# Sample scores of a hybrid decoder step: column groups for four sequences, key buffers, own logits turned, row bias in the key phase

**Profile.** One profiled execution on the slowest core, in us unless ns is written; L12 is line 12 of the kernel. 1 busy time (PEld: TensorE's weight loads), 2 busy tenths in 40 slices (PEclk: granted clock), 3 DMA queues, 4 the chain that ended last, 5 costly groups with the idle time before them and its releaser, 6 DMA issues.

```text
span 1726.9 us, 32250 instructions
## 1 busy us (share of the span) xinstructions
PE 1686.6 (98%) x12511; PEld 1630.4 (94%) x12511; DVE 987.0 (57%) x1372; ACT 702.4 (41%) x1043; POOL 119.5 (7%) x217
## 2 busy tenths in 40 slices
PE   8999999999999998999999999999999999999997
PEld 7999999878799998999899999999999999999996
DVE  4457667655369995666764444444444444445545
ACT  4434434456453333333443433343334333434333
POOL 1012222312211100000000000000000000000000
PEclk9999999999999999999999999999999999999998
DMA  6579999877558876677588888876688888557661
GB/s 218 153 258 315 327 318 338 264 225 220 182 194 287 282 272 193 218 242 245 172 276 276 250 251 269 256 233 226 220 274 251 253 265 261 176 170 238 204 186 55
DMA packets 204398, 410.75 MB, mean 238 GB/s; under 512 B 11900, under 2 KB 105366, under 8 KB 200096
## 3 DMA queue, kind: packets, MB, share of 16 engines
q1 hardware_dynamic: 178384, 254.41, 45.8%
q10 hardware_dynamic: 7488, 91.33, 16.4%
q0 software_dynamic: 18448, 63.93, 11.2%
HBM read 403.47 MB, written 94.92 MB: 289 GB/s over the span
## 4 chain that ended last, share of the span: by engine, by line
PE 94%; DVE 3%; ACT 2%; issue 1%; DMA 0%; SPq 0%; ACTq 0%; DVEq 0%
PE bank L1409 91%; PE bank L1412 3%; DVE U L1323 0%; DMA xs_s<-in_x_sample_dram 0%; ACT SP L712 0%; DVE wlo L986 0%; DVE U L1316 0%; ACT PT L732 0%; ACT whi L637 0%; ACT FT L662 0%; DVE RS L1342 0%; DVE PV L1213 0%; DVE PV L1204 0%; DVE VST L1201 0%; DVE SP L1058 0%
## 5 line engine op out<-in xcount | busy, mean ns | idle before, releaser
L986 DVE TENSOR_TENSOR wlo<-raw,whi 128x1024 fp32r<-128x1024 f32 x473 | 576.9, 1224 | 614.5 <-ACT whi L637 613.7
L637 ACT ACTIVATE whi<-raw 128x1024 fp32r<-128x1024 f32 x473 | 499.6, 1060 | 805.1 <-PE bank L1409 649.5
L1409 PE MATMUL bank<-X1H,whi 128*128 128x288 f32 x1408 | 417.0, 296 | 1.8 <-DVE X1L L1330 1.6
L1409 PE MATMUL bank<-X1L,whi 128*128 128x288 f32 x1408 | 415.4, 295 | 0.0
L1409 PE MATMUL bank<-X1H,wlo 128*128 128x288 f32 x1408 | 414.0, 294 | 0.0
L1409 PE MATMUL bank<-XH,whi 128*128 128x288 f32 x1248 | 380.3, 305 | 0.7 <-issue 0.6
L1409 PE MATMUL bank<-XL,whi 128*128 128x288 f32 x1248 | 369.4, 296 | 0.0
L1409 PE MATMUL bank<-XH,wlo 128*128 128x288 f32 x1248 | 368.2, 295 | 0.0
L1409 PEld LDWEIGHTS bank<-X1H,whi 128*128 128x128 f32 x1408 | 263.7, 187 | 2.5 <-issue 2.0
L1409 PEld LDWEIGHTS bank<-X1H,wlo 128*128 128x128 f32 x1408 | 265.2, 188 | 0.0
L1409 PEld LDWEIGHTS bank<-X1L,whi 128*128 128x128 f32 x1408 | 264.2, 188 | 0.0
(11 more groups left out here) (253 smaller groups left out, 1582.0 us busy)
## 6 DMA issues: line engine op xcount, KB each, us to landing
raw<-in_w_ffn_in_dram SPq DMA_DIRECT2D x176, 512.0 KB, 4.7
raw<-in_w_in_dram SPq DMA_DIRECT2D x156, 512.0 KB, 5.5
out_dram<-in_cache_b_dram ACTq DMA_DIRECT2D x28, 2336.0 KB, 11.3
raw<-in_w_ffn_out_dram SPq DMA_DIRECT2D x88, 512.0 KB, 4.4
KST<-in_cache_b_dram POOLq DMA_DIRECT2D x32, 512.0 KB, 4.9
QST<-tok_scratch POOLq DMA_DIRECT2D x32, 512.0 KB, 6.9
VST<-in_cache_b_dram POOLq DMA_DIRECT2D x16, 1024.0 KB, 7.1
raw<-in_w_out_dram SPq DMA_DIRECT2D x32, 512.0 KB, 5.1
```

What stands on the lines that cost most here:

```text
L637: nc.scalar.activation(whi[s][:, :], raw[s][:, :], ACT.Copy).then_inc(hi_done, 1)
L986: nc.vector.tensor_tensor(wlo[s][:, :], raw[s][:, :], whi[s][:, :].bitcast(F32), ALU.subtract).then_inc(lo_done, 1)
L1409: return nc.tensor.matmul(out, lhsT, rhs, start=start, stop=stop, **kw)
```

**Timings so far.**

| what | us |
|---|---|
| median of three runs | 1732.72 |
| the profiled execution's own time | 1728.97 |
| its span | 1726.9 |
| TensorE busy in the span | 1686.6 (98%) |
| VectorE, ScalarE, GpSimd busy | 987.0, 702.4, 119.5 |
| share of TensorE in the chain that ended last | 94% |
| ScalarE's copy of 512 columns of turned keys | 0.60 |
| the last of the 32 units ends | 322.2 |
| GpSimd's loads and copies for the row bias (410.2 to 420.2) | 10.0 |
| DMA, mean over the span | 238 GB/s |

**Computes.**

```python
def window_attention_step(q, k, v, cache, rel_bias, sink):          # mixer A, cache (8, 128, 2, 2, 64)
    kv_all = jnp.concatenate([cache, jnp.stack([k, v], axis=2)], axis=1)
    bias = rel_bias_for(rel_bias, dist, 0, A_Q_HEADS).reshape(A_KV_HEADS, A_GROUP, t, lc + t)
    s = jnp.einsum('btkgd,bckd->bkgtc', q, kv_all[:, :, 0]) * SCALE + bias
...
def dilated_attention_step(q, k, v, cache, win, dil, rel_bias, h0): # mixer B, three groups
    kvg = jnp.take(kv_all, jnp.maximum(idx, 0), axis=1)
    s = jnp.einsum('bthd,btjhd->bhtj', q, kvg[:, :, :, 0]) * SCALE + bias[:, None, :]
```

**Patch.**

- Row bias: the tables are loaded and built on GpSimd right after the last unit, the products stand before the last chunk of the key phase (banks 0 and 1 instead of 6 and 7), and VectorE adds them there.
- Cached keys: ten tiles of four turns (eight of B, two of A with four sequences each) instead of eight of six; three PSUM banks in turn, seven SBUF buffers for B and one for A instead of two; the first four tiles stand among the last prompt couples. Two of the key loads are issued earlier, in gate 1.
- Cached logits: four sequences at once, in the order head pair, then sequence, so that neighbours write different groups of 32 output rows (column groups of TensorE). A's queries lie on both halves of the partitions.
- Own logits: keys as weights (32 columns), all queries (256 columns) moving, three groups into three groups of rows of bank 7; ScalarE copies them and two turns bring them back.
- Eight copies of the B2 cache move from this stage into the first pass of the second feed-forward product.

```diff
@@ ScalarE
-            act.wait_ge(pt_used, 40)
-            load_keys(K1[:, 0:2, :], 2, 4, ck_in[2])
-            load_keys(K1[:, 2:6, :], 4, 8, ck_in[3])
-            for b in range(DB):
-                if b >= 2:
-                    copy_b2(14 + b)
-                act.wait_ge(kts_pe, b + 1)
-                if b >= 2:
-                    act.wait_ge(kts_used, b - 1)
-                kt, b0 = KTS[b % 2], 4 + 2 * (b % 2)
-                nc.scalar.activation(kt[:, 0, :], bank[b0][:, 0:512], ACT.Copy)
-                nc.scalar.activation(kt[0:64, 1, 0:256], bank[b0 + 1][0:64, 0:256], ACT.Copy).then_inc(kts_ready, 1)
+            for q, (kind, b) in enumerate(KEY_TILES):
+                act.wait_ge(kts_pe, q + 1)
+                dst = KTB[b % 7][:, :] if kind == "b" else KTA[:, 4 * b:4 * b + 4, :].rearrange("p b k -> p (b k)")
+                nc.scalar.activation(dst, bank[4 + q % 3][:, 0:512], ACT.Copy).then_inc(kts_ready, 1)
+                if q == 3:
+                    act.wait_ge(own_pe, 1)
+                    nc.scalar.activation(OWN[:, :], bank[7][0:96, 0:2 * P], ACT.Copy).then_inc(own_ready, 1)
@@ ScalarE, feed-forward, second product
+                    if half == 0 and k % 11 in (1, 8):
+                        copy_b2(16 + 2 * (k // 11) + (k % 11) // 8)
@@ TensorE, key phase
             keys_a(2)
+            pe.wait_ge(samp_in, 64)
+            pe.wait_ge(relt_done, 20)
+            for g in range(BG):
+                mm(bank[0][:, g * P:g * P + P], RELT[:, g, :], OHB[:, g * P:g * P + P], True, True)
...
+            ins.then_inc(rowbias_pe, 1)
             keys_a(3)
@@ TensorE, between gates 1 and 2
+            def cached_logits(bb, tiles):
+                pe.wait_ge(kts_ready, tiles)
+                for pr in range(4):
+                    for b4 in range(4):
+                        b = 4 * bb + b4
+                        mm(bank[bb][32 * b4:32 * b4 + 32, 0:P], QBD[:, 0, pr, b, :], KTB[b % 7][:, pr * P:pr * P + P],
+                           pr == 0, pr == 3)
+                for b4 in range(4):
+                    b = 4 * bb + b4
+                    for kv in range(2):
+                        v = slice(64 * kv, 64 * kv + 64)
+                        ins = mm(bank[2 + kv][32 * b4:32 * b4 + 32, bb * NKEY_A:bb * NKEY_A + P],
+                                 QAS[v, b].rearrange("p g t -> p (g t)"), KTA[v, b, :], True, True)
+                ins.then_inc(kts_used, 1)
+
             values(COUPLES - 2)
-            turns(COUPLES - 1, 0)
-            turns(COUPLES - 1, 1)
-            values(COUPLES - 1)
...
-            for b in range(DB):
-                if b + 1 < DB:
-                    cached_keys(b + 1)
-                cached_logits(b)
...
+            turns(COUPLES - 1, 0)
+            key_tile(0)
+            turns(COUPLES - 1, 1)
+            key_tile(1)
...
+            values(COUPLES - 1)
+            key_tile(2)
+            key_tile(3)
             pe.wait_ge(qbd_done, 24)
+            pe.wait_ge(o_read, 12)
+            for pr in range(4):
+                for g in range(BG):
+                    ins = mm(bank[7][NS * g:NS * g + NS, 0:2 * P], KB[:, 4 * g + pr, SEQ:T],
+                             QBD[:, g, pr].rearrange("p b r -> p (b r)"), pr == 0, pr == 3)
+            ins.then_inc(own_pe, 1)
+            key_tile(4)
+            key_tile(5)
+            cached_logits(0, 5)
+            key_tile(6)
+            key_tile(7)
+            pe.wait_ge(own_ready, 1)
             for bb in range(2):
-                for g in range(BG):
-                    for pr in range(4):
-                        ins = mm(bank[bb][:, 3 * P + NS * g:3 * P + NS * g + NS],
-                                 QBD[:, g, pr, 4 * bb:4 * bb + 4, :].rearrange("p b r -> p (b r)"),
-                                 KB[:, 4 * g + pr, SEQ:T], pr == 0, pr == 3)
+                ins = turn(bank[bb][:, 3 * P:3 * P + 96], OWN[:, P * bb:P * bb + P], 96)
             ins.then_inc(rows_ready, 1)
+            key_tile(8)
+            key_tile(9)
+            cached_logits(1, 10)
```

More of the change, by code:

```diff
@@ L175, in value_step @@
             return b, VALUE_ORDER[c - first]
+KEY_TILES = (("b", 0), ("b", 1), ("b", 2), ("b", 3), ("a", 0), ("b", 4), ("a", 1), ("b", 5), ("b", 6), ("b", 7))
 def table_row(c):
@@ L226, in build @@
         KX = at("KX", [P, 512], 206656)
+        KTB = [at(f"KTB{i}", [P, 512], o) for i, o in enumerate(
+            (138496 + 12288, 138496 + 14336, R5 + 5120, R5 + 7168, R5 + 9216, R5 + 11264, 201472))]
+        KTA = at("KTA", [P, DB, P], 197376)
         KA = at("KA", [P, DB, P], 156416 + 8 * TB)
@@ L239, in build @@
         QBD = at("QBD", [P, BG, 4, DB, 32], R3)
-        KTS = [at("KTS0", [P, 2, 512], R3 + 12288), at("KTS1", [P, 2, 512], R5 + 5120)]
+        OWN = at("OWN", [96, 2 * P], R3 + 16384)
         R4 = 156416
@@ L260, in build @@
         VNA = at("VNA", [NS, P], 194816)
-        QAS = at("QAS", [64, 2, DB, 8, DS], 195328)
+        QAS = at("QAS", [P, DB, 8, DS], 195328)
         SRB = at("SRB", [P, 2, NKEY_B], 197376)
@@ L311, in build @@
         ROWSEL = at("ROWSEL", [8, P], R6 + 2432)
-        QLO = at("QLO", [64, 8, NS], R6 + 3072)
+        QLO = at("QLO", [P, 4, NS], R6 + 3072)
         SINK2 = at("SINK2", [8, 2], R6 + 2944)
@@ L342, in build @@
         ck_in = [sem(f"ck_in{i}") for i in range(4)]
-        kts_pe = sem("kts_pe"); kts_ready = sem("kts_ready"); kts_used = sem("kts_used")
+        own_pe, own_ready = sem("own_pe"), sem("own_ready"); kts_pe = sem("kts_pe"); kts_ready = sem("kts_ready"); kts_used = sem("kts_used")
         rows_ready, rows_m, rows_e, rows_p = sem("rows_ready"), sem("rows_m"), sem("rows_e"), sem("rows_p")
@@ L528, in _ @@
                 bias_tiles(c)
+            pool.wait_ge(unit_done, 32)
+            pool.dma_start(OHB[:, :], ohb).then_inc(samp_in, 16)
+            pool.dma_start(OHA[:, :], oha).then_inc(samp_in, 16)
+            pool.dma_start(BIB[:, :, :], maskb).then_inc(samp_in, 16)
+            pool.dma_start(BIA[:, :, :, :], maska).then_inc(samp_in, 16)
+            nc.gpsimd.memset(RELT[:, :, :], 0.0).then_inc(relt_zero, 1)
+            pool.wait_ge(relt_zero, 1)
+            for s, h0 in enumerate((QH, QH + BH, QH + 2 * BH, 0, BH)):
+                for t in range(DS):
+                    q = slice(32 * t, 32 * t + 32)
+                    dst = RELT[q, s, :].rearrange("p (b h t) -> p b h t", b=4, t=DS)[:, :, :, t]
+                    nc.gpsimd.tensor_copy(dst, REL4[q, h0:h0 + 8].unsqueeze(1).broadcast_to([32, 4, 8])
+                                          ).then_inc(relt_done, 1)
             pool.wait_ge(ft_copied, 32)
-            pool.dma_start(QLO[:, :, :], QA[64:128, :, SEQ:T]).then_inc(qas_in, 16)
+            pool.dma_start(QLO[0:64, :, :], QA[64:128, 0:4, SEQ:T]).then_inc(qas_in, 16)
+            pool.dma_start(QLO[64:128, :, :], QA[0:64, 4:8, SEQ:T]).then_inc(qas_in, 16)
             pool.wait_ge(ft_ready, 45)
@@ L552, in _ @@
                 bias_tiles(c)
[L554 to L570, removed]
+            pool.wait_ge(s_read, 2 * couples(ROUNDS - 2)[-1] + 2)
             for g in range(BG):
@@ L573, in _ @@
                     pool.wait_ge(qbd_done, 8 * g)
+                    pool.wait_ge(t_ready, 2 * couples(ROUNDS - 2)[-1] + 2)
                 nc.gpsimd.memset(QBD[:, g], 0.0).then_inc(qbd_zero, 1)
@@ L586, in _ @@
                     pool.wait_ge(rowbias_done, 2)
-                    pool.wait_ge(kts_used, 8)
+                    pool.wait_ge(kts_used, 2)
                 if b >= 2:
@@ L782, in _ @@
                     gate_raw(1, 1)
+                if a == 2:
+                    act.wait_ge(pt_used, 2 * COUPLES_B)
+                    load_keys(K1[:, 0:2, :], 2, 4, ck_in[2])
+                    load_keys(K1[:, 2:6, :], 4, 8, ck_in[3])
                 turned(c - 1, 0)
@@ L813, in _ @@
                                      accum_out=SLS[:, r:r + 1]).then_inc(rows_e, 1)
-            copy_b2(22)
-            copy_b2(23)
             act.wait_ge(rows_m, 6)
@@ L1111, in _ @@
             dve.wait_ge(unit_done, 32)
+            dve.wait_ge(samp_in, 64)
+            dve.wait_ge(rowbias_pe, 1)
+            for bb in range(2):
+                ins = nc.vector.tensor_tensor(BIB[:, bb, :], bank[0][:, 0:NKEY_B], BIB[:, bb, :], ALU.add)
+                if bb == 1:
+                    ins.then_inc(rowbias_done, 1)
+            for bb in range(2):
+                ins = nc.vector.tensor_tensor(BIA[:, bb, :, :], bank[1][:, 0:2 * NKEY_A].rearrange("p (k n) -> p k n", k=2),
+                                              BIA[:, bb, :, :], ALU.add)
+                if bb == 1:
+                    ins.then_inc(rowbias_done, 1)
             for r in range(ROUNDS_B):
@@ L1131, in _ @@
                     output(c - 2)
+            dve.wait_ge(ft_copied, 32)
+            dve.wait_ge(qas_in, 32)
+            for kv in range(2):
+                q = slice(64 * kv, 64 * kv + 64)
+                for par in range(2):
```

(91 more changed lines are left out.)

**Predicted.** TensorE was taken to bound the kernel (98% busy). Terms of -7.5, -1.5, -5, -2, -1 and +1.5 us summed to -15.5 us, so 1717.2 us, range 1711 to 1724.

**After the run.** The changed kernel took 1710.22 us (median of four runs, 1707.57 to 1711.69) beside 1731.2 us for the kernel before on the same chip (four runs, 1727.76 to 1734.02).

What follows compares the result with a forecast made beforehand.

Steps and rivals of the forecast that it cites:

- cached products: Between gates 1 and 2: 96 overlapping product passes of the cached logits need some 5 us in place of 12.4, -7.5 us.
- own logits: Between gates 1 and 2: 48 passes in 7.2 us become 24 overlapping passes and two turns, about 2.3 us, -5 us.
- row bias, net of what the key phase pays: Its 3.3 us between the gates are moved, not removed, and cost perhaps 2.5 in the key phase: -1 us.
- last couple, turns of keys, waits for ScalarE: Between gates 1 and 2: filled waits -2 us, forty turns replacing 48 -1.5 us, waiting for ScalarE's last copies +1.5 us.
- TensorE's own stream is the time, and what leaves it leaves the time: TensorE bounds the kernel; the 36.3 us stage before gate 2 is wholly its own, so work removed there shortens the time.
- The cached products cost at least 0.05 us a pass: Cached logits: eight passes of 16 columns take 0.42 us, so passes overlap and one costs at least about 0.05 us.
- Key turns fill the last couple's waits: Between 446.31 and 451.06, 4.8 us hold 2.5 us of work; turns of keys fill the waits, -2 us.
- Fewer turns: Cached keys between gates 1 and 2: forty turns of 0.12 us replace 48, -1.5 us.
- Waits for ScalarE: ScalarE has ten copies of 0.60 us and the own logits' one; TensorE waits for the last ones, +1.5 us.
- The tables in the key phase and the moved copies cost nothing: GpSimd builds tables in 10 us from 322.2, needed near 334: little or no wait; eight moved cache copies are small.
- three events named as the way to end slower: Column groups overlap badly at 128 columns, GpSimd is late in the key phase, moved copies delay feed-forward weight loads.
- 1737 us: Time if nothing is won and some 4 us each are lost to late GpSimd and delayed feed-forward weight loads.

**Why the prediction was right in its direction and too small.**

The main cause of the gain is that the cached logits' products of four sequences run beside each other in TensorE's column groups. They took 12.4 us (eight times 1.55) and take 2.8 (twice 1.39): 9.6 of the 21.3 us between the profiled spans. Runs of variants of the changed kernel take this apart. With the products sequence by sequence, eight passes of B and four of A in turn, they took 10.6 us and the kernel 1717.2 in place of 1710.2. With B's passes in one piece, but still one sequence behind the other, 5.5 us and 1712.1. With the four sequences taking turns at each head pair, 2.8 us. So the larger step (5.1 us) is that nothing of another shape stands between the sequences, and the exchange of two loops gives 2.8; the 1.8 from 12.4 to 10.6 go with A's queries on both halves of the partitions, where four passes took 0.34 us for 0.55; no run separates this part.

The Trainium skill, page "TensorE: Matmul & The Clock Gate", Part 3, section "The mechanism", says that matmuls on different tiles of the array run side by side, each a few nanoseconds behind the one before, and Part 3's table has 2.38 times for three column groups; the passes here, 0.007 us apart from group to group in the trace and 1.01 us for four groups against 3.96 us (four times 0.99) one sequence at a time, agree that groups run side by side, with 3.9 times. With passes of another shape between two sequences there was no overlap between them.

The forecast of 1717.2 us was a sum of terms, 15.5 us in all, taken from a median of 1732.72. Measured were 21.3 us between the profiled spans and 21.0 between the medians. Two steps failed: the price of a cached product was set too high, and the clock was put at nothing without a reason.

| term | forecast | measured |
|---|---|---|
| cached products | 7.5 | 9.6 |
| own logits | 5 | 5.2 |
| row bias, net of what the key phase pays | 1 | 1.6 |
| last couple, turns of keys, waits for ScalarE | 2 | 3.6 |
| first four chunks of gate 2 | 0 | 1.3 |

The measured terms are start-to-start distances on TensorE. The four chunks took 14.21 us (482.65 to 496.86) and take 12.90 (462.19 to 475.09); the fourth term is what is left of the 23.06 us: 23.06 - 9.6 - 5.2 - 3.34 - 1.31. It was forecast as 2 us for filled waits and 1.5 for fewer turns, less 1.5 for waits for ScalarE.

- **TensorE's own stream is the time, and what leaves it leaves the time: right.** The stage and the chunks behind it became 23.06 us shorter and the key phase 1.9 longer; the rest of the kernel, in pieces of up to 0.7 us either way, adds 0.2 to the gain and so nearly cancels.
- **The cached products cost at least 0.05 us a pass: the term most off (7.5 us for 9.6).** This was read from passes of 16 columns, which took 0.42 us for eight, but those were only eight and the time to start them was counted in. In a row of 48 a pass costs 0.029 us: four groups' passes take no longer than one group's.
- **The clock was left out of the sum: the step that failed in kind.** In the kernel before, TensorE had half clock in part of the row bias, in part of the old own logits and in the first 3 us of gate 2: about 5 us lost in the profiled execution, none in the changed kernel there. It hides in several terms: the row bias fell from 3.34 to 1.77 us for the same passes, and gate 2 gave 1.3 us that no term had. For the larger part it is shown by a run, in its profiled execution: with the old own logits alone put back, the clock fell again in their 48 passes (6.85 us at 0.77, then 3.75 us of gate 2 at 0.50), which cost 3.3 us of work and 3.2 of clock, and the kernel took 1714.9 us in place of 1710.2. The own logits' term of 5 us was right as a number (7.21 to 2.02), but 1.9 of it were clock.
- **The row bias: a gain of 1 us by moving it: right in size, wrong in reason.** It is worth nothing by its place: with it put back between the gates, ahead of the last couple, it took 1.99 us at full clock and the kernel 1709.2. What it gained (3.34 to 1.77 us) was nearly all the clock: 1.4 of the 1.6 us by the granted share of 0.57. Why the clock fell there in the kernel before stays open: with the row bias in the exact old place behind nearly the same waits, 1.85 us idle of 4.59 where it was 2.01 of 4.75, the clock stayed at 1.00.
- **Key turns fill the last couple's waits, 2 us: right in size, but not by the key turns alone.** In the couple's stretch the waits were 2.0 us (0.67, 0.58 and 0.76) and are 0.23. With nothing in them, and the row bias in its old place, the stage was 4.2 us longer, 2.2 of it beside the row bias. With only the first two tiles of key turns taken out it was 0.55 us longer, as the turned strided logits and the new keys' products still stood there.
- **Fewer turns, 1.5 us: too high.** Eight turns at the stated 0.12 us are 1.0 us. Eight sets of about 0.8 us became ten of about 0.5, 1.1 us less.
- **Waits for ScalarE, 1.5 us: too high.** They are 0.25 and 0.74 us; before there was one of 0.29, so 0.7 more.
- **In no term:** the turned strided logits and the new keys' products, in two groups in place of four, took 1.1 us for 2.05 (0.3 of it clock), and the last couple's own passes 2.3 for 2.7. With the three bullets above this is the 3.6 us of the table.
- **The tables in the key phase and the moved copies cost nothing: right.** GpSimd's last copy starts at 332.5 and TensorE asks at 333.7, so the margin is about one us; the feed-forward stretch stayed busy throughout at 261 GB/s. So none of the three events named as the way to end slower came. Its 1737 us was also added up wrongly: twice 4 us on 1732.7 are 1740.7.

The clock's part is not the same in each execution. With the same last couple and row bias, the kernel before had 0.57 in the row bias and the variant with it in the old place 1.00. Over 14 other executions of the kernel before, the mean granted clock of the whole span ran from 0.989 (1734.0 us) to 0.996 (1726.4 us), beside 0.995 or 0.996 in the four of the changed kernel. The Trainium skill, page "TensorE: Matmul & The Clock Gate", section "What's actually happening", says that the activity monitor runs freely and does not start with the kernel, so that the place of a change of clock varies between runs. By that rule the same waits can cost the clock in one execution and not in another; the spread over the 14 executions agrees, but which of their stretches were at half clock is not shown.

**What to carry to other kernels.**

Small products that write different groups of 32 rows should stand together, with the groups changing fastest and no turn or product of another shape between them; buffers and copies are arranged so that this is possible, for four passes of another shape between two groups ended the overlap here. Read the granted clock of the stretch that a change touches, and of the few us behind it, before any term is summed: at half clock the weight chunks' passes came 0.24 us apart in place of 0.13, and what follows such a stretch can gain too. Work moved into a wait brings only the part of the wait that nothing else fills, so price it by what the end of the stage moves.

**What the runs showed of the hardware that was not expected.**

- The clock fell while TensorE was busy throughout, in passes with 128 weight columns and only 32 moving ones: to 0.73 over 7.21 us in the kernel before and to 0.77 over 6.85 us with this form of the own logits put back. The form with 32 weight columns and 256 moving ones kept 1.00 over its 1.86 us; whether the form or the short time did that, no run shows.
- Passes of one sequence behind another, all of one shape, overlapped without any interleaving in the program: 32 in 2.39 us, 0.075 us each, where eight by themselves took 0.99.
- The low clock at the end of the values products was longer or shorter from kernel to kernel without any change to them (0.93, 0.86 or 0.80 over 25 us). From the last values products to the last pass of TensorE the traces differ by 1.9 us at most (1067.6 to 1069.5 us), as much as some of the experiments moved.
